# Hybrid decoder trunk: the prompt's compressed scores ahead of the samples' weighted sums, the second group's sliding keys behind tile 29

### What does this kernel compute?

```python
z = einsum('btd,dn->btn', x, w_in) + b_in        # queries, keys, values, gates
# compressed branch: chunks of 16 keys, two-layer MLP -> k_cmp, v_cmp
lc = einsum('bhgqd,bnhd->bhgqn', qh, k_cmp) + bias[t5_bucket(dist_c)]
p_c, _ = masked_softmax(lc, dist_c >= 0)
o_c = einsum('bhgqn,bnhd->bhgqd', p_c, v_cmp)
# selected blocks (top 16 of 64 keys each), sliding window of 512, each with its own softmax
o = g[..., 0:1] * o_c + g[..., 1:2] * o_s + g[..., 2:3] * o_w
# dilated attention: windows 128, 512, 2048 at dilation 1, 4, 16
mixed = gm[:, :, 0] * (y_nsa @ w_br_nsa) + gm[:, :, 1] * (y_dil @ w_br_dil)
x = layer_norm(ALPHA * x + mixed @ w_o)
x = layer_norm(ALPHA * x + square(relu(x @ w_ff1)) @ w_ff2)
```

### Which lines change?

The compressed scores, from `pc_mm`, move ahead of the second group's `values` and into PSUM banks 0 and 2. The first unit's scores move to just behind `values`, into banks 6 and 7 (units now take 6 and 7, then 4 and 5). ScalarE takes the exponential of the compressed scores before it copies the samples' output; VectorE finishes the whole compressed softmax before it adds the first unit's bias. One `fill(4)` moves behind the transposes of the compressed probabilities. In SyncE's queue the second group's sliding keys are issued behind tile 29 instead of tile 24.

```diff
@@ SyncE @@
-                for t in range(20, 25):
+                for t in range(20, 30):
                     load_tile(t)
                 load_kv(3)
-                for t in range(25, 32):
+                for t in range(30, 32):
                     load_tile(t)
@@ ScalarE @@
                     if g:
                         keep_gate(1)
                         keep_gate(2)
+                        act.wait_ge(pc_sub.sem, pc_sub.after(l, 1))
+                        A.activation(cmp_all, cmp_all, ACT.Exp).then_inc(pc_exp.sem, 1)
...
                 p_exp(0)
-                act.wait_ge(pc_sub.sem, pc_sub.after(l, 1))
-                A.activation(cmp_all, cmp_all, ACT.Exp).then_inc(pc_exp.sem, 1)
                 act.wait_ge(pc_t.sem, pc_t.after(l, 1))
                 A.copy(cmp_pt, bank(2)).then_inc(pc_pt.sem, 1)
@@ VectorE @@
-                    lg, S, b = plog[par], st[:, par], 4 + 2 * par
+                    lg, S, b = plog[par], st[:, par], 6 - 2 * par
...
-                                           bank(6 + r, 0, 128).rearrange("p (a n) -> p a n", n=16)[:, :, 0:15],
+                                           bank(2 * r, 0, 128).rearrange("p (a n) -> p a n", n=16)[:, :, 0:15],
...
                 V.tensor_tensor(cmp_all, cmp_all, over_keys(selw[:, 0, 0:16]), ALU.subtract).then_inc(pc_sub.sem, 1)
-                p_bias(0)
                 dve.wait_ge(pc_exp.sem, pc_exp.after(l, 1))
...
                 V.tensor_tensor(cmp_all, cmp_all, over_keys(selw[:, 3, 0:16]), ALU.mult).then_inc(pc_prob.sem, 1)
+                p_bias(0)
@@ TensorE @@
                     if g == 0:
                         page_scores(1, 0)
+                    else:
+                        pe.wait_ge(kp_ev.sem, kp_ev.after(l, 1))
+                        pe.wait_ge(swap.sem, swap.after(l, 1))
+                        for qt in range(2):
+                            for ch in range(4):
+                                for r in range(2):
+                                    rows = slice(64 * r, 64 * r + 64)
+                                    last = mm(bank(2 * r, 16 * (4 * qt + ch), 15), zf[rows, QN + ch, 128 * qt:128 * qt + 128],
+                                              kpT[rows, 0 if ch // 2 == r else 1, 0:15])
+                        last.then_inc(pc_mm.sem, 1)
...
                     values(63, 14, lambda i: vc[:, i])
                     if g:
+                        pe.wait_ge(gt_ev.sem, gt_ev.after(l, 3))
+                        p_scores(0)
                         fill(4)
...
-                fill(4)
...
-                last.then_inc(pc_mm.sem, 1)
-                pe.wait_ge(dn_y.sem, dn_y.after(l, 2))
...
                 def p_scores(u):
-                    nk, b = 128 * (qt + 1), 4 + 2 * (u % 2)
+                    nk, b = 128 * (qt + 1), 6 - 2 * (u % 2)
                     if u == 1:
-                        pe.wait_ge(pc_sub.sem, pc_sub.after(l, 1))
+                        pe.wait_ge(dn_y.sem, dn_y.after(l, 2))
...
-                p_scores(0)
                 pe.wait_ge(pc_prob.sem, pc_prob.after(l, 1))
                 for k in range(4):
                     last = tr(bank(2, 128 * k, 128), cmp_p[:, 128 * k:128 * k + 128])
                 last.then_inc(pc_t.sem, 1)
+                fill(4)
                 p_scores(1)
                 pe.wait_ge(pc_pt.sem, pc_pt.after(l, 1))
```

More of the change, by code:

```diff
@@ L323, in build @@
         cmp_p, cmp_pt = kt[:, 1, :], kt[:, 0, :]
+        cmp_all = cmp_p.rearrange("p (a n) -> p a n", n=32)[:, :, 0:15]
         spare = pages[:, :, :, :].rearrange("p a b c -> p (a b c)")
@@ L1084, in p_out @@
                     last.then_inc(y_ev.sem, 1)
-                cmp_all = cmp_p.rearrange("p (a n) -> p a n", n=32)[:, :, 0:15]
                 p_exp(0)
-                act.wait_ge(pc_sub.sem, pc_sub.after(l, 1))
-                A.activation(cmp_all, cmp_all, ACT.Exp).then_inc(pc_exp.sem, 1)
                 act.wait_ge(pc_t.sem, pc_t.after(l, 1))
@@ L1734, in second_tile, with p_scores @@
                     transposed_cmp(t, t % 2)
+                def p_scores(u):
+                    kind, x, qt = UNITS[u]
+                    nk, b = 128 * (qt + 1), 6 - 2 * (u % 2)
+                    cols = slice(128 * qt, 128 * qt + 128)
+                    if u == 1:
+                        pe.wait_ge(dn_y.sem, dn_y.after(l, 2))
+                    if u >= 2:
+                        pe.wait_ge(biased.sem, biased.after(l, u - 1))
+                    if kind == "nsa":
+                        for i, (direct, swapped) in enumerate(((KSEL, KSEL_SW), (KWIN, KWIN_SW))):
+                            for r in range(2):
+                                rows = slice(64 * r, 64 * r + 64)
+                                last = mm(bank(b + r, 256 * i, nk), zf[rows, QN + x, cols], zf[rows, direct if x // 2 == r else swapped, 0:nk])
+                    elif kind == "pair":
+                        for g in range(3):
+                            for r in range(2):
+                                rows = slice(64 * r, 64 * r + 64)
+                                last = mm(bank(b + r, 128 * g, 128), zf[rows, QD + 2 * g + x, cols], zf[rows, KD + 2 * g + x, 0:128])
+                    else:
+                        rows = slice(64 * (x % 2), 64 * (x % 2) + 64)
+                        for g in range(3):
+                            last = mm(bank(b + g // 2, 256 * (g % 2), nk), zf[rows, QD + 2 * g + x // 2, cols], zf[rows, KD + 2 * g + x // 2, 0:nk])
+                    last.then_inc(sc_mm.sem, 1)
                 done = [0]
@@ L1866, in _ @@
                             second_tile(t)
-                fill(4)
[L1870 to L1880, removed]
-                last.then_inc(pc_mm.sem, 1)
-                pe.wait_ge(dn_y.sem, dn_y.after(l, 2))
-                def p_scores(u):
-                    kind, x, qt = UNITS[u]
-                    nk, b = 128 * (qt + 1), 4 + 2 * (u % 2)
-                    cols = slice(128 * qt, 128 * qt + 128)
-                    if u == 1:
-                        pe.wait_ge(pc_sub.sem, pc_sub.after(l, 1))
[L1890 to L1906, removed]
                 def p_transpose(u):
```

### What did one profiled run look like?

One profiled execution on the slowest core, in us unless ns is written; L12 is line 12 of the kernel. 1 busy time (PEld: TensorE's weight loads), 2 busy tenths in 40 slices (PEclk: granted clock), 3 DMA queues, 4 the chain that ended last, 5 costly groups with the idle time before them and its releaser, 6 DMA issues.

```text
span 1540.6 us, 22035 instructions
## 1 busy us (share of the span) xinstructions
PE 1424.1 (92%) x8182; PEld 1095.0 (71%) x8182; DVE 340.1 (22%) x838; ACT 292.9 (19%) x749; POOL 156.9 (10%) x256
## 2 busy tenths in 40 slices
PE   7999959899999899999989997798999989999995
PEld 4777747667767677777767776576776767777774
DVE  1222041344412211000122213223442221110002
ACT  1112132243310211000021223313432021010002
POOL 2111415100001000000201122330000000000000
PEclk9999989999999999999999999899999999999998
DMA  9996445675654456555935652667657445555661
GB/s 283 237 240 164 124 109 152 204 261 190 215 191 166 164 190 241 190 194 191 283 110 181 188 158 77 144 193 236 221 175 246 174 164 190 190 190 191 215 211 40
DMA packets 212758, 288.16 MB, mean 187 GB/s; under 512 B 14186, under 2 KB 201788, under 8 KB 211388
## 3 DMA queue, kind: packets, MB, share of 16 engines
q1 hardware_dynamic: 193573, 190.25, 41.0%
q10 hardware_dynamic: 9047, 71.53, 12.3%
q0 software_dynamic: 10048, 25.19, 6.2%
HBM read 277.03 MB, written 72.49 MB: 227 GB/s over the span
## 4 chain that ended last, share of the span: by engine, by line
PE 88%; DVE 5%; DMA 2%; ACT 2%; issue 2%; SPq 1%; ACTq 0%; DVEq 0%
PE psum L1572 80%; PE psum L1576 8%; DMA pages<-in_cache_nsa_kv 1%; DMA w<-in_cmp_w 1%; DVE arena L1545 1%; DVE pt L1448 0%; ACT xT L1152 0%; DMA pages<-out 0%; DVE logit L1336 0%; SPq L560 0%; ACT logit L1056 0%; DVE logit L1506 0%; DVE arena L1548 0%; DVE arena L1543 0%; DVE logit L1315 0%
## 5 line engine op out<-in xcount | busy, mean ns | idle before, releaser
L1572 PE MATMUL psum<-arena,w_ring 128*128 128x288 f32 (+2 forms) x2816 | 680.3, 405 | 12.2 <-ACT arena L1152 9.3
L1572 PEld LDWEIGHTS psum<-arena,w_ring 128*128 128x128 f32 x2816 | 536.8, 191 | 157.1 <-issue 17.3
L1572 PE MATMUL psum<-xT,w_ring 128*128 128x288 f32 x1408 | 362.6, 411 | 0.2 <-issue 0.2
L1572 PEld LDWEIGHTS psum<-xT,w_ring 128*128 128x128 f32 x1408 | 261.2, 191 | 77.9 <-issue 12.6
L1145 ACT ACTIVATE arena<-arena 128x576 f32<-128x576 f32 x16 | 10.7, 683 | 369.7 <-DVE arena L1543 369.7
L1554 DVE TENSOR_TENSOR arena<-arena 128x288 f32 x64 | 29.3, 459 | 224.8 <-ACT arena L1162 224.8
L1162 ACT ACTIVATE arena<-psum 128x288 f32<-128x288 f32 x64 | 26.3, 411 | 222.1 <-PE psum L1572 222.1
L787 POOL DMA_DIRECT2D pages<-in_cache_nsa_kv x64 | 38.4, 600 | 264.5 <-ACT regrouped L905 132.6
L1560 DVE SCALAR_TENSOR_TENSOR arena<-arena,psum 128x288 f32 x16 | 6.6, 451 | 245.2 <-PE psum L1572 245.2
L1576 PE MATMUL psum<-ident,regrouped 128*128 128x128 f32 x364 | 57.5, 289 | 3.4 <-ACT regrouped L905 2.0
L1245 DVE COPY arena<-psum 128x512 f32<-128x512 f32 x66 | 45.5, 691 | 49.3 <-PE psum L1576 48.0
(11 more groups left out here) (234 smaller groups left out, 1077.6 us busy)
## 6 DMA issues: line engine op xcount, KB each, us to landing
w_ring<-in_w_ff SPq DMA_DIRECT2D x64, 1024.0 KB, 5.5
w_ring<-in_w_in SPq DMA_DIRECT2D x44, 1024.0 KB, 6.4
out<-in_cache_dil_w ACTq DMA_DIRECT2D x8, 1984.0 KB
pages<-in_cache_nsa_kv POOLq DMA_DIRECT2D x64, 192.0 KB, 4.0
pages<-in_cache_nsa_kv SPq DMA_DIRECT2D x64, 192.0 KB, 5.0
w_ring<-in_w_o SPq DMA_DIRECT2D x8, 1024.0 KB, 7.2
out<-in_cache_nsa_win ACTq DMA_DIRECT2D x8, 992.0 KB
arena<-in_cache_dil_w SPq DMA_DIRECT2D x46, 128.0 KB, 5.4
```

Of the source, the lines that this page charges most:

```text
L1572: return T.matmul(out, w, x, start=start, stop=stop, **kw)
```

### How fast was the old version?

| | |
|---|---|
| median of 3 runs | 1544.22 us (1543.42 to 1544.73) |
| the profiled execution | 1542.27 us, span 1540.6 us |
| TensorE busy | 1424.1 us (92%) |
| VectorE, ScalarE, GpSimd busy | 22%, 19%, 10% |
| chain of waits | TensorE 88%, VectorE 5%, DMA 2%, ScalarE 2% |
| TensorE's waits for the scaled compressed probabilities (kt, L1479) | 11.1 us in 2, longest 5.6 |
| TensorE's waits for page tiles | 14.0 us in 7, longest 4.9 |
| granted clock, 302 to 304 us, 306 to 312 us, 314 to 318 us | 1.00, 0.50, 0.83 |
| DMA rate, 221 to 225, 229 to 233, 237 to 241 us | 274, 223, 206 GB/s |

### What did the forecast say?

TensorE was taken to bound the kernel (92% busy), so only its idle time pays: 1544.2 - 9 (compressed scores) - 3 (sliding keys) = 1532 us, 8 in 10 between 1525 and 1539.

### What happened to the run time?

The kernel needs nearly the same time, 0.32% less.

The changed kernel takes 1539.16 us (median of 7 runs, 1537.46 to 1540.71) against 1543.79 us before in the same sessions: ratio 0.9968, 95% interval 0.9956 to 0.9981. It is faster by 4.6 us, where 12 us were forecast, and its time lies just above the forecast range of 1525 to 1539 us. The profiled execution has a span of 1537.5 us, with TensorE still 93% busy.

What follows compares the result with a forecast made beforehand.

Steps and rivals of the forecast that it cites:

- What bounds the place: Whole kernel: TensorE bounds it, 92% busy and 88% of the chain of waits; only its idle time pays.
- both long waits that the prediction named: TensorE's idle 5.53 us for the scaled compressed softmax and its 4.92 us wait for tile 25, once per layer each.
- The early scores: Compressed scores: chain starts about 6 us earlier; 5.5 - 1.3 + 0.5, some 4.5 us a layer, 9 us in all.
- 0.5 us won from the clock: After the compressed scores' idle time: the clock, 0.50 from 306 to about 315 us, falls less, worth about 0.5 us.
- The wait that returns: At ScalarE's copy of the transposed probabilities, behind the fourth gate and four exponentials: a new wait of about 1.3 us.
- this load: Third gate weights, waiting for the weighted sums: with the relative-bias load, less cover, may take 1 us of the gain.
- The sliding keys: Second group's key loads behind tile 29: gain of 1.5 us a layer, 3 us in all, not 4.9.
- The sum: Whole kernel: 1544.2 - 9 - 3 = 1532 us.
- The way to a slower kernel: Keys land after the last tile, bias load later: TensorE idles 4 us a layer more, about 1549 us; slower: 0.03.

### Why was the prediction half right?

**What bounds the place: right, as far as it went.** TensorE is the bound, and both long waits that the prediction named did go. But idle time was not all that could be won or lost: the clock at which TensorE's busy time ran counted too, on both sides of the sum.

**The early scores: right in mechanism, and near in size, in part by luck.** Forecast was a gain of 4.5 us a layer: a wait of 5.5 us gone, 1.3 us of waiting returned, 0.5 us won from the clock. From the second group's probability copies to the first gate pieces of the prompt's first unit, TensorE took 20.79 and 20.85 us before and 15.87 and 16.42 us after, 4.9 and 4.4 us less. With the early scores alone the kernel took 1531.14 us, 0.9924 (0.9899 to 0.9949) of the kernel before. Two terms missed in opposite directions. The wait that returned was about 1 us a layer longer than forecast, and the clock gave about 1 us more: before, the transposes of the compressed probabilities and the second unit's scores ran at half clock behind the long wait, and took 3.1 us together; now, at full clock, they take 1.7 us, a gain of 1.4 us in either layer.

**The wait that returns: too small, and ended by another hand.** Forecast were 1.3 us for ScalarE's copy of the transposed probabilities. In the kernel after, TensorE waited 2.06 us in the first layer and 2.61 in the second. The copy ended at 310.29 us, and TensorE started at 310.88, when the third pair of gate weights, issued at 303.60 us and 7.2 us on the way, had landed (310.79). In the second layer the copy ended at 1060.12 us, the weights, issued at 1054.35, landed at 1061.16, and TensorE started at 1061.25. By the copy alone the waits would have been 1.5 to 1.6 us, an estimate from these times, near the forecast. The weights' load hangs on the end of the weighted sums, which now come later against the rest. The prediction had named this load, and up to 1 us for it, but left it out of its sum.

**The sliding keys: the step that failed.** Forecast was a gain of 1.5 us a layer from issuing the second group's sliding keys (1 MB) behind tile 29 instead of tile 24. The move costs time: alone, the kernel took 1546.88 us, 1.0033 (1.0018 to 1.0048) of the kernel before, and with the keys put back behind tile 24 the full change goes from 1539.16 us (0.9968 of the kernel before) to 1531.14 us (0.9924). This is the main cause of the small gain: the early scores bring 0.76%, and the late keys take back 0.44% of the time on top of them and 0.33% when moved alone. In the profiled execution TensorE's wait of 4.92 us for tile 25 went and one of 5.98 us for tile 30 came, and over both layers the stretch from the first group's output to the first scores against the sliding keys took 5.2 us more.

The prediction had the right facts on the table: the bytes must pass before the same point, and would hold up tile 30. It counted them as bytes only, and drew a gain from the end of the first wait. Three things were missed or sized at nothing.

- The late place adds idle time. Against the kernel with the early scores alone, the full change left TensorE idle 4.4 us more over these stretches of both layers, of 6.4 us that they took more. With the keys behind tile 24, TensorE stood once for tile 25 (4.82 us in the first layer) and then worked through the tiles about as fast as they landed, at first at half clock, with hardly a wait. With the keys behind tile 29 it went through tiles 25 to 29 at full clock with small waits, and then stood 5.98 us for tile 30 with no other tile on hand. Its waits for tiles in the first layer came to 8.9 us against 6.7.
- The half-clock time behind a wait moved with it onto work that fills TensorE. The other 2.0 of the 6.4 us are longer instructions. The granted clock before was 0.50 from 227 to 235 us, when tiles still paced TensorE, and 1.00 from 240 to 245; after, it was 0.61 from 240 to 245, and 0.52 against 1.00 from 990 to 995 us in the second layer. The first four transposes of the sliding keys took 0.60 us in both layers of all three kernels with the keys behind tile 24; with the keys later, in five kernels of two layers each, they took 0.79 to 1.06 us in nine cases of ten. With only a quarter of the keys' bytes this was the whole difference: late and early loads left TensorE waiting 2.03 and 1.90 us for the tile behind them, but over the stretches of both layers the late one kept it busy 5.3 us longer with the same matmuls and idle 1.3 us less. In the medians the late kernel took 1532.54 us and the early one 1526.21. No run held the clock fixed, so what the late place would cost at full clock stays open.
- What is behind the keys in the queue pays for them, wherever they stand. With four times fewer bytes, SyncE's half of tile 30 landed 5.1 us after its issue instead of 9.4; issued as one load instead of four, 0.7 us of issuing in place of 2.2, it still took 9.4 us in the first layer and 12.3 in the second. Behind tile 31, the last, the kernel took 1539.45 us, no different from behind tile 29, and TensorE waited 4.98 us for the prompt's page, which was next in the queue. The Trainium skill, DMA: Bandwidth & Descriptors, section Queues, rings and completion order, says that each DMA engine takes the descriptors of a ring in order; by that rule small loads wait out a large one ahead of them, and the traces agree, with 9.4 and 5.1 us.

Order in SyncE's queue is not the whole of it. GpSimd's half of tile 30, in another queue, took 7.8 us as well, against 4.8 with a quarter of the keys' bytes, so the queues also share what the DMA engines can move. And GpSimd, which does not stand behind the keys, began its next loads, the samples' values (64 KB each), at 232.90 us, 7.9 us before TensorE got tile 30; before the change it began them at 237.16 us, 1.0 us before TensorE took tile 30. How much of the new wait these loads cost, no run separates.

**The sum.** The 9 us forecast from the early scores were near the 9.35 us that their stretch lost over both layers. The 3 us forecast from the keys turned into a loss of 5.2 us in the stretch of the tiles. 9.35 - 5.2 = 4.2 us, with 4.6 measured between the medians and 3.1 between the two profiled executions. The way to a slower kernel that the prediction named, some 4 us more of idle time a layer at the tiles and at the scores, came only in part: at the tiles TensorE was idle 2.2 and 1.2 us more than before, at the scores less than before.

### What carries over to other kernels?

Moving a large load back in a queue does not remove its bytes; it picks who waits. Look for a place where the consumer has little dense work directly behind the wait, which here was ahead of tile 25 and not ahead of or behind the last two tiles, and expect the half-clock time to travel with the wait. When one change has two parts, price each by where its own stretch ends, and run each alone: here one part took back about half of what the other was worth.

### What did the runs show of the hardware?

The clock did not always answer alike to like waits. In the kernel with the early scores alone, eight gate pieces (16 matmuls) took 4.12 us behind a wait of 2.37 us in the first layer and 7.12 us behind one of 2.64 us in the second.

The timeline of that kernel, both layers.

```profile
307.57 4.12 PE L1570 MATMUL psum<-xT,w_ring 128*128 128x288 f32 x16 [2.37 <-ACT kt L1091]
...
1051.88 7.12 PE L1570 MATMUL psum<-xT,w_ring 128*128 128x288 f32 x16 [2.64 <-issue]
```

So two waits that differ by 0.3 us differ by 3.0 us in what comes behind them. The same shows between executions: with a quarter of the keys loaded late, those at a mean granted clock of 0.977 to 0.979 took 1528.4 to 1530.8 us, and those at 0.975 to 0.976 took 1534.3 to 1536.9. The Trainium skill, TensorE: Matmul & The Clock Gate, section What's actually happening, says that the gate follows how busy the engine has lately been; these rows agree that it falls after idle time, and show that the same program falls on either side of it.
